# Pooling groups issued as a software pipeline of three, with doubled buffers and one more weight slot

**Profiler page.** How to read it: one execution, slowest core, us unless ns; L and a number is a source line. 1 busy time by engine, 2 the same in 40 slices (tenths; PEclk the granted TensorE clock), 3 DMA queues, 4 the chain that set the end, 5 groups by cost and what they waited for, 6 DMA issues and landing times.

```text
span 3774.8 us, 39323 instructions; the slowest of 8 cores (3682.5 to 3774.8 us)
## 1 busy us (share of the span) xinstructions
PE 3020.9 (80%) x14703; PEld 1471.7 (39%) x14944; DVE 831.9 (22%) x1364; ACT 571.1 (15%) x1055; POOL 443.6 (12%) x460
## 2 busy tenths in 40 slices
PE   2327678777687845899997898998799998798997
PEld 1213235354353522444443443443344443343443
DVE  0123531514324141200013200012310012300012
ACT  1222202305032150200001200001200001200001
POOL 1000000000000000111121111121111121111121
PEclk7658888887888967899998899999899999899999
DMA  8945248364654429999999999999999999999997
GB/s 129 160 99 95 59 81 95 61 86 65 98 79 73 73 56 178 114 126 149 159 161 200 120 124 144 153 165 198 128 129 145 154 173 194 137 118 137 156 146 132
DMA packets 683994, 476.50 MB, mean 126 GB/s; under 512 B 35392, under 2 KB 667424, under 8 KB 676768
## 3 DMA queue, kind: packets, MB, share of 16 engines
q0 software_dynamic: 630912, 382.24, 84.1%
q1 hardware_dynamic: 52896, 91.73, 7.9%
HBM read 830.92 MB, written 25.21 MB: 227 GB/s over the span
## 4 chain that ended last, share of the span: by engine, by line
PE 52%; DMA 33%; DVE 7%; issue 4%; ACT 3%; another core or an unknown queue 0%; SPq 0%; DVEq 0%; ACTq 0%; POOLq 0%; POOL 0%
PE ps L909 18%; PE ps L931 16%; DMA arena<-w_up 16%; PE ps L505 6%; DMA arena<-cs 5%; PE ps L885 5%; DMA arena<-x 4%; PE ps L783 3%; DMA catT<-arena 3%; PE ps L688 2%; PE ps L339 1%; ACT arena L379 1%; DMA arena<-modrows 1%; ACT arena L425 1%; DMA out<-arena 1%
## 5 line engine op out<-in xcount | busy, mean ns | idle before, releaser
L909 PE MATMUL ps<-arena 128*128 128x512 bf16 x5516 | 1233.6, 383 | 87.7 <-DMA arena<-w_up 48.4
L909 PEld LDWEIGHTS ps<-arena 128*128 128x128 bf16 x5632 | 551.9, 99 | 768.5 <-issue 126.6
L931 PE MATMUL ps<-arena 128*128 128x512 bf16 x2760 | 605.5, 379 | 3.0
L505 PE MATMUL ps<-arena 128*128 128x512 bf16 x2000 | 455.9, 388 | 65.1 <-DMA arena<-w_in 37.9
L931 PEld LDWEIGHTS ps<-arena 128*128 128x128 bf16 x2816 | 275.6, 98 | 332.2
L916 DVE TENSOR_TENSOR arena<-ps,arena 128x512 bf16<-128x512 f32 x176 | 121.8, 692 | 1188.8 <-PE ps L909 1188.8
L885 PE MATMUL ps<-arena 128*128 128x512 bf16 x1003 | 241.2, 402 | 137.6 <-DMA arena<-catT 75.5
L505 PEld LDWEIGHTS ps<-arena 128*128 128x128 bf16 x2048 | 203.1, 100 | 315.6 <-issue 87.4
L914 ACT ACTIVATE arena<-ps 128x512 f32<-128x512 f32 x176 | 105.1, 597 | 1150.8 <-PE ps L909 1150.8
L379 ACT ACTIVATE arena<-arena 128x2048 bf16<-128x2048 f32 x48 | 91.4, 1904 | 1090.1 <-DVE arena L940 625.1
L339 PE MATMUL ps<-arena 128*1 128x256 bf16 x768 | 126.8, 335 | 142.6 <-DVE arena L343 106.3
(11 more groups left out here) (92 smaller groups left out, 1541.9 us busy)
## 6 DMA issues: line engine op xcount, KB each, us to landing
arena<-w_gate POOLq DMA_DIRECT2D x88, 1024.0 KB, 40.2
arena<-w_up POOLq DMA_DIRECT2D x88, 1024.0 KB, 34.9
arena<-w_down POOLq DMA_DIRECT2D x176, 512.0 KB, 9.5
arena<-w_ada POOLq DMA_DIRECT2D x48, 1024.0 KB, 14.9
arena<-x SPq DMA_DIRECT2D x32, 1024.0 KB, 11.7
arena<-w_out POOLq DMA_DIRECT2D x32, 1024.0 KB, 35.3
arena<-w_in POOLq DMA_DIRECT2D x20, 1024.0 KB, 14.1
arena<-cs SPq DMA_DIRECT2D x32, 512.0 KB, 5.1
```

Of the source, the lines that this page charges most:

```text
L505: ins = e.matmul(PS[bank][:, :], lhsT=slab[:, kc, fc * 128:(fc + 1) * 128], rhs=hT[:, kc, tt * 512:(tt + 1) * 512], start=(kc == 0), stop= ...
L909: ins = e.matmul(PS[bank][:, :], lhsT=slab[:, kc, jj * 128:(jj + 1) * 128], rhs=ctile[:, kc, :], start=(kc == 0), stop=(kc == KC - 1))
L931: ins = e.matmul(PS[bo + m][:, :], lhsT=actT[:, j, m * 128:(m + 1) * 128], rhs=slab[:, a, :], start=(j == 0), stop=(j == NFC - 1))
```

**Starting point.**

| quantity | value |
|---|---|
| runs | 3758.97 and 3853.47 us |
| profiled execution | 3776.32 us, span of its slowest core (6) 3774.8 us |
| spans of the 8 cores | 3682.5 to 3774.8 us |
| TensorE busy (matmul) | 3020.9 us, 80% of the span |
| VectorE busy | 831.9 us, 22% |
| ScalarE busy | 571.1 us, 15% |
| chain that ended last | PE 52%, DMA 33%, DVE 7% |
| granted TensorE clock, mean of the core | 0.894 |

**Reference program.**

```python
h = rmsnorm(x, norm1_g[l]) * (1.0 + sc1) + sh1
proj = h @ w_in[l]                        # 2048 -> 5120: [pool | q | k | v | g]
u_pool = proj[..., :o]                    # o = 1024, 4 groups of 256
# per group, window w = 2, 4, 8, 16:
lo = jnp.clip(t - w // 2, 0, S); hi = jnp.clip(t + w // 2, 0, S)
outs.append((cs[:, hi] - cs[:, lo]) / count - ug)     # cs: running sum of ug
pool_out = jnp.einsum('bsgc,gcd->bsgd', pooled, pool_w[l])
pool_out = pool_out.reshape(B, S, POOL_WIDTH) * pool_scale[l]
# retention heads on q, k, v, g give ret_out
mixed = jnp.concatenate([pool_out, ret_out], axis=-1) @ w_out[l]
x = x + g1 * mixed
# then a dense SwiGLU feed-forward (2048 -> 5632 -> 2048) and a final RMSNorm
```

**Patch.** The loop over groups becomes a generator in three stages (projection, window sums, pool matmuls and store), run with a window of three, in which older groups are recorded after younger ones within a round (the pipeline helper goes over its active generators in reverse). `upad` and `pooledT` get two copies. A fifth weight slot lies over the third `xh` tile and `junk`; the retention heads' root-mean-square uses a tile of its own, `junk3`, in its place. The ring of the feed-forward stage leaves the new slot out, as it left out the other aliased one.

```diff
+    wslot.append(ar.t[0:128, off_xh + 8192:off_xh + 16384].bitcast(BF16))
+    B_ws.append(Buf("ws_alias2"))
+    B_ws[-1].w = tok_f2
+    d_ws.append(sc.dsem("dws_alias2"))
...
-    upad = ar.alloc((2, S + 16), F32)
+    upad = ar.alloc((2, 2, S + 16), F32)
...
-    pooledT = ar.alloc((2, S), BF16)
+    pooledT = ar.alloc((2, 2, S), BF16)
...
-    for gi in range(4):
-        w = 2 << gi
+    def pool_gen(gi):
+        g2 = gi % 2
+        L = S + 16
         slab, bs = w_in_slab(gi * 256)
...
         for fc in range(2):
             for tt in range(4):
                 bank = inproj_group(slab, bs, fc, tt)
...
+        yield
+        for fc in range(2):
+            up = upad[:, g2, fc, :]
...
+        yield
         for dc in range(2):
...
+    run_pipeline([pool_gen(gi) for gi in range(4)], 3)
...
+    junk3 = ar.alloc((DH,), BF16)
...
-        rs, Bs = rms_rstd(PS[obank][:, 0:256], [], DH, excl=[PB[obank]])
+        rs, Bs = rms_rstd(PS[obank][:, 0:256], [], DH, excl=[PB[obank]], jbuf=junk3)
...
-    ring4 = [0, 1, 2] + list(range(4, len(wslot)))
+    ring4 = [0, 1, 2] + list(range(5, len(wslot)))
```

More of the change, by code:

```diff
@@ L349, in load_pp @@
                allow_slow_non_contiguous=True)
+    off_xh = ar.off
     xh_all = ar.alloc((3, D), BF16)
@@ L369, in build_nc, with rms_rstd @@
     PT = [PS[4][:, :].bitcast(BF16), PS[5][:, :].bitcast(BF16)]
-    def rms_rstd(src_ap, src_bufs, width, excl=()):
+    def rms_rstd(src_ap, src_bufs, width, excl=(), jbuf=None):
+        jb = junk if jbuf is None else jbuf
         slot = statc[0] % 16
@@ L378, in rms_rstd @@
         rs = stat[:, col + 2:col + 3]
-        sc.op("act", lambda e: e.activation(out=junk[:, 0:width], in_=src_ap, func=AF.Square, accum_out=ss),
+        sc.op("act", lambda e: e.activation(out=jb[:, 0:width], in_=src_ap, func=AF.Square, accum_out=ss),
               reads=src_bufs, writes=[B_junk, Bs] + list(excl))
@@ L473, in build_nc @@
     d_ws.append(sc.dsem("dws_alias"))
+    wslot.append(ar.t[0:128, off_xh + 8192:off_xh + 16384].bitcast(BF16))
+    B_ws.append(Buf("ws_alias2"))
+    B_ws[-1].w = tok_f2
+    d_ws.append(sc.dsem("dws_alias2"))
     m_p2 = ar.mark()
-    upad = ar.alloc((2, S + 16), F32)
-    B_up = [Buf("up0"), Buf("up1")]
+    upad = ar.alloc((2, 2, S + 16), F32)
+    B_up = [[Buf(f"up{g_}{f_}") for f_ in range(2)] for g_ in range(2)]
     sa = ar.alloc((S + 16,), F32)
@@ L483, in build_nc @@
     d_invc = [sc.dsem("dinvc0"), sc.dsem("dinvc1")]
-    pooledT = ar.alloc((2, S), BF16)
-    B_pooled = [Buf("pooled0"), Buf("pooled1")]
+    pooledT = ar.alloc((2, 2, S), BF16)
+    B_pooled = [[Buf(f"pooled{g_}{f_}") for f_ in range(2)] for g_ in range(2)]
     stg = [ar.alloc((S,), BF16) for _ in range(2)]
@@ L493, in build_nc @@
         sc.dma("pool", d_pw, pw[:, gi], pool_w[gi].rearrange("(cc p) d -> p cc d", p=128), reads=[B_fence2], writes=[B_pw])
-    sc.op("dve", lambda e: e.memset(upad, 0.0), writes=B_up)
+    sc.op("dve", lambda e: e.memset(upad, 0.0), writes=[b_ for bb in B_up for b_ in bb])
     abank = [0]
@@ L512, in w_in_slab @@
         return load_w(w_in[:, c0:c0 + 256].rearrange("(kc p) n -> p kc n", p=128), 4096, v3(256))
-    for gi in range(4):
-        w = 2 << gi
+    def pool_gen(gi):
+        g2 = gi % 2
+        L = S + 16
         slab, bs = w_in_slab(gi * 256)
-        sc.dma("sp", d_invc[gi % 2], invc_sb[gi % 2], invc[gi], writes=[B_invc[gi % 2]])
+        sc.dma("sp", d_invc[g2], invc_sb[g2], invc[gi], writes=[B_invc[g2]])
         for fc in range(2):
@@ L520, in build_nc @@
                 bank = inproj_group(slab, bs, fc, tt)
-                sc.op("act", lambda e, bank=bank, fc=fc, tt=tt: e.activation(out=upad[:, fc, 8 + tt * 512:8 + (tt + 1) * 512],
+                sc.op("act", lambda e, bank=bank, fc=fc, tt=tt: e.activation(out=upad[:, g2, fc, 8 + tt * 512:8 + (tt + 1) * 512],
                                                                           in_=PS[bank][:, :], func=AF.Copy),
[L523 to L528, removed]
+                      writes=[PB[bank], B_up[g2][fc]])
+        yield
+        for fc in range(2):
+            up = upad[:, g2, fc, :]
             sc.op("dve", lambda e, up=up: e.tensor_tensor(out=sa[:, 1:L], in0=up[:, 0:L - 1], in1=up[:, 1:L], op=ALU.add),
-                  reads=[B_up[fc]], writes=[B_sa])
+                  reads=[B_up[g2][fc]], writes=[B_sa])
             cur, curB, oth, othB, lo = sa, B_sa, sb, B_sb, 1
@@ L539, in build_nc @@
                 cur, curB, oth, othB, lo = oth, othB, cur, curB, nlo
[L540 to L543, removed]
+            sc.op("dve", lambda e, cur=cur, oth=oth: e.tensor_tensor(out=oth[:, 8:8 + S], in0=cur[:, 8:8 + S], in1=invc_sb[g2], op=ALU.mult),
+                  reads=[curB, B_invc[g2]], writes=[othB])
+            sc.op("dve", lambda e, oth=oth, up=up, fc=fc: e.tensor_tensor(out=pooledT[:, g2, fc, :], in0=oth[:, 8:8 + S], in1=up[:, 8:8 + S], op=ALU.subtract),
+                  reads=[othB, B_up[g2][fc]], writes=[B_pooled[g2][fc]])
+        yield
         for dc in range(2):
@@ L549, in build_nc, with fn @@
                 abank[0] += 1
-                def fn(e, bank=bank, dc=dc, tt=tt, gi=gi):
+                def fn(e, bank=bank, dc=dc, tt=tt):
                     ins = None
@@ L554, in fn @@
                         ins = e.matmul(PS[bank][:, :], lhsT=pw[:, gi, cc, dc * 128:(dc + 1) * 128],
-                                       rhs=pooledT[:, cc, tt * 512:(tt + 1) * 512], start=(cc == 0), stop=(cc == 1))
+                                       rhs=pooledT[:, g2, cc, tt * 512:(tt + 1) * 512], start=(cc == 0), stop=(cc == 1))
                     return ins
-                sc.op("pe", fn, reads=[B_pw] + B_pooled, writes=[PB[bank]])
+                sc.op("pe", fn, reads=[B_pw] + B_pooled[g2], writes=[PB[bank]])
                 col = gi * 2 + dc
```

**Estimate beforehand.** In pooling, TensorE was taken to set the pace, idling in its program order for VectorE's sums; 31.9 + 11 + 2, about 45 us, off undisturbed runs of 3759 and 3776 us gave 3725 us, range 3690 to 3785.

**Effect.** The edit saved 1.5% of the run time.

The changed kernel took 3740.22 us (median of 11 runs, 3692.63 to 4083.24) against 3831.33 us (median of 10 runs, 3758.97 to 4122.32). The ratio is 0.9851 with a 95% interval of 0.9776 to 0.9925: faster by 0.75% to 2.24%. The medians also hold slow runs, in the longest of which the four cores of one die had a granted clock of about 0.80 against 0.90 on the others; the ratio compares fast runs alone, which took 3692.63 to 3740.22 us after the change. The profiled execution took 3745.69 us (3776.32 before).

A forecast was written before the change was run, and what follows sets the result against it.

The forecast's parts named there:

- The first three waits: TensorE's idle times before the pool matmuls of groups 0 to 2: all 31.9 us go, hidden under the next projections.
- The last wait: TensorE's 16.15 us before the last group's pool matmuls: two sets of pool matmuls, 5 to 6 us each, fill about 11.
- The evictions that wait for the stores of two staging tiles: Behind projection 3: the two staging tiles may make the pool matmuls' evictions wait for the stores; no size given.
- Group 0's pool matmuls: On TensorE in pooling: following a running TensorE, they may take about 4 instead of 5.7 us, counted as 2.
- The fifth weight slot: Extra weight slot: worth nothing, since no wait for a weight slab stands in the retention heads.
- The way to slower: Slab requests sharing DMA and deeper prefetch eat the gain: about 3850 us; chance of slower by over 2%: 0.04.
- five slabs asked for at once: At the first weight slab, on which TensorE already waits 37.9 us: five slabs requested together share the DMA with it.
- The deeper prefetch: In the retention heads: prefetching more weight slabs slows the rotary part's cosine loads, head after head; no separate size.
- The sum: Pooling gains of 31.9 + 11 + 2, about 45 us or 1.2%, all on the path, as later stages start earlier.

**Why the prediction was nearly right, and which term was too large.**

The main cause: TensorE no longer stands still for VectorE's window sums after each projection, because the next projection is recorded ahead of the pool matmuls. The stretch from the first projection of pooling to the first projection of the retention heads fell from 188.9 to 149.4 us (mean of the 8 cores), and the whole kernel became faster by 1.5% (0.75% to 2.24%); it had been forecast at 3725 us, faster by 1.2%, which lies among the runs that the ratio compares (3692.63 to 3740.22 us).

**The first three waits, 31.9 us, were to vanish: they did.** Before, TensorE stood 8.21, 10.69 and 13.03 us ahead of the pool matmuls of groups 0 to 2. After, on the same core, the first three projections are one run of 85.29 us. That the slot and the doubled buffers alone do not do it was shown by a kernel with all of the change but a window of one, so that the groups run one after the other: its waits were 8.20, 10.72, 13.02 and 16.17 us, its pooling 189.5 us, and its time 1.0009 of before (0.9975 to 1.0042). So the order is the cause; whether it needs the doubled buffers was not run. The Trainium skill, in "Perfetto Trace Analysis", section "Optimization Strategy", says that a gap which keeps coming back on the engine that should be saturated can mean too little SBUF or PSUM for the next tile. Here that agrees only in part: the doubled buffers alone left all four gaps, since TensorE works in its program's order, and the lack of a buffer showed only once the order was changed.

**The last wait, 16.15 us, was to shrink by 11: this term was mis-sized.** The forecast let the two groups' pool matmuls that now stand ahead of the last group's fill 11 of the 16 us. On core 6, the tail, from the end of the fourth projection to the heads' first, took 26.56 us before (472.49 - 445.93) and 32.12 after (441.22 - 409.10). The row of before at which it ends:

```profile
472.49 15.54 PE L505 MATMUL ps<-arena 128*128 128x512 bf16 x63 [5.05 <-DMA catT<-arena]
```

As two more groups' pool matmuls, 5.88 + 6.50 us of the stretch before, now lie in it, it saves 26.56 + 12.38 - 32.12 = 6.8 us, not 11. The forecast took VectorE to be free to go on. But three groups are under way and the pooled tile has two copies: VectorE's last operation on groups 2 and 3 waited 7.8 and 5.5 us until the pool matmuls of groups 0 and 1 had read the copy, and those stand behind the projections of groups 2 and 3. So its sums ended 21.2 us behind the last projection. With a third copy of the pooled tile, in the room of the fifth weight slot, both waits were gone, the sums ended 15.9 us behind it, and the stretch from the first projection of pooling to the heads' first fell by another 5.9 us, from 149.6 without the slot to 143.7. Its tail took 26.65 us (429.58 - 402.93), and the same reckoning then gives 12.3 us, about what had been forecast: what the forecast left out was the copy. The evictions that wait for the stores of two staging tiles, which the forecast named without a price, cost 6.25 us of waiting before group 2's matmuls; with two pooled copies this lay in the shadow of VectorE (group 2's matmuls ended at 426.2, VectorE's sums at 430.3), and with three it is the larger wait of the tail (5.11 us).

**Group 0's pool matmuls were to take about 4 us instead of 5.7: they took 4.8** (381.53 - 376.76, core 6). The matmuls themselves went from a median of 626 to 379 ns: before, they followed a pause of 8.21 us at a granted clock of 0.63, after, a running TensorE at 1.00. The pool matmuls of groups 2 and 3, which still follow pauses of 6.25 and 4.34 us, ran at 0.50 and 0.55. But ScalarE's eight copies take 5.94 us in a row, and the last matmuls waited for them:

```profile
379.95 0.59 PE L561 MATMUL ps<-arena 128*128 128x512 bf16 x2 [0.19 <-ACT arena L566]
377.57 5.94 ACT L566 ACTIVATE arena<-ps,arena 128x512 bf16<-128x512 f32 x8
```

The granted clock over the whole stretch rose from 0.85 to 0.93 of full speed on core 6, which mixes the levels of 1.2 and 2.4 GHz; the first three projections, together 85.61 us before (30.03 + 27.79 + 27.79) and 85.29 after, hardly gained by it.

**The fifth weight slot was to be worth nothing: so it is.** Without it, the kernel took 0.9892 of before (0.985 to 0.9934) and pooling 149.6 us; the heads took 979.4 us against 983.4 with it, and 980.9 with it and the groups one after the other.

**The way to slower was real, in a small part and with another cause.** TensorE's first wait on a weight slab grew from 37.3 to 40.9 us. The forecast feared five slabs asked for at once. But without the fifth slab the wait was 40.6 us, and with five slabs and the groups one after the other 37.4 us. Single cores scatter (35.1 to 41.3 us before, 38.4 to 45.4 after), but the cause shows in the queue ahead. What the three kernels with the long wait share is that the second table of reciprocal counts, 1 MB, is issued at once with the first; before, it stood in SyncE's queue behind the first group's stores. On core 6 the second load of the pool weights was then issued after a wait of 7.41 us on the first instead of 4.95, and the first slab is issued behind the fourth: 17.5 us after the first such load in the mean, where it was 14.2 with one table, and no core of the one kind reaches the other. The deeper prefetch was also feared to slow the heads; they did not lengthen beyond their scatter (979.4 to 983.4 us against 978.5). The Trainium skill, in "DMA: Bandwidth & Descriptors", section "Queues, rings and completion order", says that each DMA engine takes turns among the queue rows that have work, packet by packet. The trace agrees as far as it goes: with a second load on SyncE's queue, the load on GpSimd's that was issued after it took longer (7.41 us against 4.95). Whether the engines take turns no run shows. Deferring the second table by itself was not tried.

**The sum.** On core 6 the terms add up: 31.9 + 0.9 + 6.8 = 39.6 of the 39.9 us by which the stretch fell there (189.48 to 149.59). In the mean of the cores, 39.5 us from the stretch, less about 3.6 us for the longer first wait, make about 36 us on the path, where 45 had been forecast. The later stages kept what was gained, as far as single executions tell: heads and rest took 978.5 and 2275.2 us before, 983.4 and 2282.0 after, 11.7 us more in all, which is well within the scatter of the cores, and in the later executions of the other three kernels 979.4 to 980.9 and 2244.7 to 2246.2, whether the groups were pipelined or not. There the mean span of the 8 cores was 3658.8 us with pipelined groups and without the slot, and 3694.6 with the groups one after the other: 35.8 us. The 1.5% of the timed runs, some 56 us, is more than the trace accounts for, but 36 us, about 1%, lie inside its interval, as do the 1.1% without the fifth slot (about 40 us of the 3735.72 that the kernel before took beside it, by the interval 25 to 56). The rest of the 56 us is shown by no stretch of any trace. That the forecast's 45 us lie nearer to 56 than the 36 of the trace is therefore chance and does not speak for its two terms that were too large, the last wait and group 0's matmuls, nor for leaving out the longer first wait.

**What to carry to other kernels.**

When an engine that runs in program order waits for a slower chain between two independent pieces of its own work, put the next piece ahead of the wait; the waits to be had can be read one by one from its timeline, and buffers alone do not remove them. Count the copies of every tile that lives across the stages, from its writer to its last reader in the new order: with three groups under way, a tile written in the second stage and read in the third, behind a younger group's first, needed a third copy, worth 5.9 us of the pooling stretch here. And look at what the new order issues early on other queues: on core 6 a table was issued 83 us before it was first read (341.22 - 257.92), and with it the first wait for weights was 3.6 us longer in the mean of the cores.

**What the runs showed that was not expected.**

With a second 1 MB table issued together with the first on SyncE's queue, GpSimd's first wait between its own small loads of 128 KB was 7.4 to 8.8 us on every core instead of 4.8 to 5.1, and TensorE's first wait for weights was 3.6 us longer in the mean of 8 cores. Group 0's pool matmuls took 4.8 us even at a granted clock of 1.00, since ScalarE's copies of 0.74 us each (5.94 us for eight) held up the last of them.
